# Every chunk of the input projection in two halves, S5 scans over 512 columns, and another head

**Trace summary.** How to read it: one execution, slowest core, us unless ns; L and a number is a source line. 1 busy time by engine, 2 the same in 40 slices (tenths; PEclk the granted TensorE clock), 3 DMA queues, 4 the chain that set the end, 5 groups by cost and what they waited for, 6 DMA issues and landing times.

```text
span 1412.7 us, 21557 instructions
## 1 busy us (share of the span) xinstructions
PE 1310.7 (93%) x8981; PEld 1022.8 (72%) x8981; DVE 756.8 (54%) x1254; ACT 376.9 (27%) x553; POOL 100.4 (7%) x116
## 2 busy tenths in 40 slices
PE   7999999999999999999999999999988999997674
PEld 5999999998788888799999985664634654653231
DVE  3889989898785385365674465112042123130227
ACT  3433333331110210353343354410012023022121
POOL 3750000000010100100100001000000000020000
PEclk9999999999999999999999999999999999998987
DMA  9444444444343633645654588999999899999993
GB/s 247 157 150 149 150 149 150 150 149 142 125 146 101 212 129 103 216 149 188 190 176 152 186 325 316 402 369 405 407 409 407 336 338 398 403 404 409 409 406 141
DMA packets 141342, 351.36 MB, mean 249 GB/s; under 512 B 21104, under 2 KB 22752, under 8 KB 141240
## 3 DMA queue, kind: packets, MB, share of 16 engines
q1 hardware_dynamic: 137432, 339.43, 66.1%
q0 software_dynamic: 3808, 10.50, 2.3%
HBM read 342.65 MB, written 7.18 MB: 248 GB/s over the span
## 4 chain that ended last, share of the span: by engine, by line
PE 71%; DVE 13%; DMA 9%; issue 3%; ACT 2%; SPq 1%; POOL 0%; DVEq 0%; ACTq 0%
PE bank L583 68%; DMA mslot<-in_w_exp_up 5%; DMA mslot<-in_w_exp_down 3%; DVE lo L1823 2%; DVE wA L1992 2%; ACT hi L1502 1%; PE bank L598 1%; DVE xpair L1998 1%; DVE wB L1999 1%; SPq L1332 1%; DVE atok L2653 1%; DVE xpair L2001 1%; DVE wA L2011 1%; DVE wB L2011 1%; DMA out<-Sf 0%
## 5 line engine op out<-in xcount | busy, mean ns | idle before, releaser
L1823 DVE TENSOR_TENSOR lo<-raw,hi 128x2048 fp32r<-128x2048 f32 x79 | 185.9, 2354 | 109.9 <-ACT hi L1502 109.5
L1502 ACT ACTIVATE hi<-raw 128x2048 fp32r<-128x2048 f32 x79 | 151.2, 1914 | 251.4 <-PE bank L583 251.4
L583 PE MATMUL bank<-XH,hi 128*128 128x264 f32 x704 | 205.5, 292 | 10.2 <-DVE lo L1823 6.0
L583 PE MATMUL bank<-XT,raw 128*128 128x264 f32 x896 | 212.5, 391 | 0.8 <-ACT GA L1599 0.8
L583 PE MATMUL bank<-XL,hi 128*128 128x264 f32 x704 | 201.3, 286 | 0.0
L583 PE MATMUL bank<-XH,lo 128*128 128x264 f32 x704 | 200.2, 284 | 0.0
L583 PEld LDWEIGHTS bank<-XT,raw 128*128 128x128 f32 x896 | 167.4, 191 | 32.0 <-issue 4.1
L583 PE MATMUL bank<-mslot,Xg 128*32 128x512 f32 (+1 forms) x1024 | 140.5, 636 | 30.5 <-DMA mslot<-in_w_exp_up 30.5
L583 PEld LDWEIGHTS bank<-XH,hi 128*128 128x128 f32 x704 | 133.6, 190 | 17.1 <-issue 8.7
L583 PEld LDWEIGHTS bank<-XL,hi 128*128 128x128 f32 x704 | 133.7, 190 | 0.0
L583 PEld LDWEIGHTS bank<-XH,lo 128*128 128x128 f32 x704 | 133.4, 189 | 0.0
(11 more groups left out here) (440 smaller groups left out, 2116.9 us busy)
## 6 DMA issues: line engine op xcount, KB each, us to landing
raw<-in_w_in SPq DMA_DIRECT2D x72, 1024.0 KB, 5.1
mslot<-in_w_exp_gate SPq DMA_DIRECT2D x128, 512.0 KB, 10.3
mslot<-in_w_exp_up SPq DMA_DIRECT2D x128, 512.0 KB, 12.0
mslot<-in_w_exp_down SPq DMA_DIRECT2D x60, 1024.0 KB, 14.0
raw<-in_w_out SPq DMA_DIRECT2D x16, 1024.0 KB, 5.0
mslot<-in_w_ple_gate SPq DMA_DIRECT2D x16, 1024.0 KB, 14.3
raw<-in_w_branch_b SPq DMA_DIRECT2D x8, 1024.0 KB, 5.0
raw<-in_w_branch_a SPq DMA_DIRECT2D x8, 1024.0 KB, 5.1
```

The costliest lines, as they stand in the source:

```text
L583: return nc.tensor.matmul(out, w, x, start=start, stop=stop)
L1502: nc.scalar.activation(hi[:, s % RH, :], raw[:, n % RD, :], ACT.Copy).then_inc(hi_done, 1)
L1823: v.tensor_tensor(lo[:, n % RD, :], raw[:, n % RD, :], hi[:, s % RH, :].bitcast(F32), ALU.subtract).then_inc(lo_done, 1)
```

**Timings so far.**

- time, median of 3 (lowest, highest): 1416.13 us (1415.57, 1417.81)
- span of the profiled execution: 1412.7 us
- busy TensorE, VectorE, ScalarE, GpSimd: 1310.7, 756.8, 376.9, 100.4 us
- first transpose; first weight product: at 5.92 us; at 23.23 us
- spacing of the first split products; from 28.6 us on: 0.22 us; 0.12 us
- masks for the samples, VectorE (`svblk`), 128x1024: 1.22 us each, 8 of them

**Computes.**

```python
z = x @ w_in                                   # (264, 2048) @ (2048, 9216)
u_a, q_b, f_b, i_b, g_b, gate_a, gate_b = jnp.split(z, SPLIT_POINTS, axis=-1)
y_a, ... = s5_mixer(u_a, ...)                  # diagonal complex scan over positions, 64 groups x 64 states
y_b, hg_new = hgrn2_mixer(q_b, f_b, i_b, g_b, lb, hg_s, gn_gain)   # gated recurrence, 8 heads of 128x128
merged = sigmoid(gate_a) * (y_a @ w_ba) + sigmoid(gate_b) * (y_b @ w_bb)
h = layer_norm(ALPHA * x + merged @ w_o, ln1_g, ln1_b)
x_new = layer_norm(ALPHA * h + hierarchical_moe(h) + sigmoid(h @ w_pg) * (p @ w_pp), ln2_g, ln2_b)
```

**Change tried.** Chunks 44 to 71 are split like the others, so XH and XL live through the whole projection: XH takes the place of XT, which is added up again from XH and XL afterwards, and the gates of branch B go into tiles that HGRN2 has finished with. The S5 steps are put at 1.15 chunks each from chunk 13 on. The eight scans of 128 columns of a pair become two of 512, with rows of decay factors that ScalarE fills, a zero in each row's first place, and the carried values added ahead of the second scan. The masks for the samples move from VectorE to ScalarE. In the head TensorE multiplies an all-ones tile 24 times, once after each pair of transposes and 8 times at the end; the samples are loaded as one 128x128 tile and transposed at once; VectorE subtracts XL straight from the bank, GpSimd takes no part; and chunk 0 goes through in two passes over its halves.

The core of the diff:

```diff
-    GA = at("GA", R_GAB, [P, KD, NT])
-    GB = at("GB", R_GAB + KD * NT * 4, [P, KD, NT])
-    XH = at("XH", R_GAB, [P, KD, NT], F32R)
-    XL = at("XL", R_GAB + KD * NT * 4, [P, KD, NT], F32R)
+    GA = at("GA", R_GAB + KD * NT * 4, [P, KD, NT])
+    GBL = at("GBL", router_at, [P, 4, NT])
+    assert router_at + 4 * NT * 4 <= sigtmp_at
+
+    def GB(J):
+
+        return (IV, FG, Q, GBL)[J // 4][:, J % 4, :]
+
+    def GB4(blk):
+
+        return (IV, FG, Q, GBL)[blk][:, 0:4, :]
+
+    XH = at("XH", R_XT, [P, KD, NT], F32R)
...
+    magz = at("magz", R_AR + 57344, [P, 2, 2, HALF])
+    onesz = at("onesz", R_AR + 59392, [P, HALF])
...
-            return 13 + 1.3 * tau if tau < 24 else 43.75 + 0.75 * (tau - 23)
+            return 13 + 1.15 * tau
...
+            def warm_up(n, b):
+                for _ in range(n):
+                    mm(bank[b][:, 0:128], ones[:, :], ones[:, :], True, True)
+
+            ring[:] = [0, 1, 2, 3, 4, 5, 6]
+            pe.wait_ge(s_ones, 1)
+            warm_up(24, 7)
...
+            nc.tensor.transpose(side("xs")[:, 0:128], xtok[:, 2, 0:128], ident[:, :]).then_inc(misc_ready, 1)
             for k in range(KD):
                 if k in (0, 4, 8):
-                    pe.wait_ge(s_x[k // 4], 48)
+                    pe.wait_ge(s_x[k // 4], 32)
                 b = side(("x", k))
-                for tt, (t0, tn) in enumerate(TOK):
+                for tt, (t0, tn) in enumerate(TOK[0:2]):
                     last = nc.tensor.transpose(b[:, t0:t0 + tn], xtok[0:tn, tt, k * 128:(k + 1) * 128],
                                                ident[0:tn, 0:tn])
                 last.then_inc(misc_ready, 1)
+                warm_up(1, 7)
...
+            warm_up(8, 3)
+
+            def first_chunk():
+
+                for half in range(2):
+                    pe.wait_ge((lo_first, lo_done)[half], 1)
+                    for m in range(4):
+                        for k in (2 * half, 2 * half + 1):
+                            cols = slice(k * 512 + m * 128, k * 512 + (m + 1) * 128)
+                            ins = mm3(bank[m][:, 0:NT], hi[:, 0, cols], lo[:, 0, cols], XH[:, k], XL[:, k],
+                                      k == 0, False)
+                ins.then_inc(chunk_used, 1)
...
-                        if xh is None:
-                            ins = mm(bank[m][:, 0:NT], raw[:, slot, cols], xraw[:, kx], first, stop)
-                        else:
-                            ins = mm3(bank[m][:, 0:NT], hi[:, hslot, cols], lo[:, slot, cols],
-                                      xh[:, kx], xl[:, kx], first, stop)
+                        ins = mm3(bank[m][:, 0:NT], hi[:, hslot, cols], lo[:, slot, cols],
+                                  xh[:, kx], xl[:, kx], first, stop)
...
-                if is_split(c):
-                    pe.wait_ge(lo_done, split_count(c) + 1)
-                    dense_chunk(c, c // 4, 4, c % 4, c % 4 == 3, XH, XL, None, c % RD, split_count(c) % RH,
-                                steps_of_quarter)
-                else:
-                    pe.wait_ge(landed[c % RD], 16 * (c // RD + 1))
-                    dense_chunk(c, c // 4, 4, c % 4, c % 4 == 3, None, None, XT, c % RD, 0, steps_of_quarter)
+                    for k in range(4 * c, 4 * c + 4):
+                        stored(("x", k))
+                if c == 0:
+                    first_chunk()
+                    continue
+                pe.wait_ge(lo_done, c + 1)
+                dense_chunk(c, c // 4, 4, c % 4, c % 4 == 3, XH, XL, c % RD, c % RH, steps_of_quarter)
...
-            for k in range(KD):
-                side_read(pool, ("x", k))
-                nc.gpsimd.tensor_tensor(XL[:, k, :], XT[:, k, :], XH[:, k, :].bitcast(F32),
-                                        ALU.subtract).then_inc(xt_done, 1)
...
+            b, read = side("xs")
+            nc.scalar.activation(XH[:, :, T:NT], b[:, 0:128].rearrange("p (s k) -> p k s", k=KD),
+                                 ACT.Copy).then_inc(xh_done, 1)
             for k in range(KD):
                 b, read = side(("x", k))
-                nc.scalar.activation(XH[:, k, :], b[:, 0:NT], ACT.Copy).then_inc(xh_done, 1)
-            act.wait_ge(landed[0], 16)
-            for half in range(2):
-                cs = slice(1024 * half, 1024 * (half + 1))
-                nc.scalar.activation(hi[:, 0, cs], raw[:, 0, cs], ACT.Copy).then_inc((hi_first, hi_done)[half], 1)
+                nc.scalar.activation(XH[:, k, 0:T], b[:, 0:T], ACT.Copy).then_inc(xh_done, 1)
+                if k == 12 or k == KD - 1:
+                    half = k // 15
+                    cs = slice(1024 * half, 1024 * (half + 1))
+                    act.wait_ge(landed[0], 16)
+                    nc.scalar.activation(hi[:, 0, cs], raw[:, 0, cs], ACT.Copy).then_inc((hi_first, hi_done)[half], 1)
...
             def high(n):
 
-                s = split_count(n)
                 act.wait_ge(landed[n % RD], 16 * (n // RD + 1))
-                if s >= RH:
-                    prev = n - RH if n - RH >= N_GLU or n < N_GLU else 4 * SPLIT_IN - RH + (n - N_GLU)
-                    act.wait_ge(chunk_used, prev + 1)
-                nc.scalar.activation(hi[:, s % RH, :], raw[:, n % RD, :], ACT.Copy).then_inc(hi_done, 1)
+                if n >= RH:
+                    act.wait_ge(chunk_used, n - RH + 1)
+                nc.scalar.activation(hi[:, n % RH, :], raw[:, n % RD, :], ACT.Copy).then_inc(hi_done, 1)
...
+            def spread(hg, hh):
+
+                if hh == 0:
+                    side_read(act, ("sv", hg))
+                else:
+                    act.wait_ge(misc_ready, misc["ou", hg, hh - 1, 1][0] + 1)
+                for s in range(NB):
+                    last = nc.scalar.activation(svblk[:, s, :], svq[:, hh * 128:(hh + 1) * 128].bitcast(F32),
+                                                ACT.Copy, scale=maskQ[:, s:s + 1])
+                last.then_inc(h_blk, 1)
...
+                for i in decay_at.get(c, []):
+                    if i == 0:
+                        act.wait_ge(s_ones, 2)
+                        side_read(act, "bus")
+                    else:
+                        act.wait_ge(xt_ready, 2 * i)
+                    for q in range(2):
+                        nc.scalar.activation(magz[:, q], onesz[:, :].unsqueeze(1).to_broadcast([P, 2, HALF]), ACT.Copy,
+                                             scale=mag[:, 2 * i + q:2 * i + q + 1]).then_inc(mag_ready, 1)
...
+                        if J == 5 * KW + KD:
+                            act.wait_ge(misc_ready, misc["sv", 0][0] + 1)
+                        if J == 5 * KW + KD + 4:
+                            act.wait_ge(h_new, HG)
+                        if J == 5 * KW + KD + 8:
+                            act.wait_ge(misc_ready, misc["os", 0, HG - 1][0] + 1)
+                        if J == 5 * KW + KD + 12:
+                            act.wait_ge(h_scread, 32)
                         dst = (U, Q, FG, IV, G)[z][:, j] if z < 5 else (
-                            GA[:, J - 5 * KW] if J < 5 * KW + KD else GB[:, J - 5 * KW - KD])
+                            GA[:, J - 5 * KW] if J < 5 * KW + KD else GB(J - 5 * KW - KD))
...
             def low(n):
 
-                s = split_count(n)
-                dve.wait_ge(hi_done, s + 1)
-                v.tensor_tensor(lo[:, n % RD, :], raw[:, n % RD, :], hi[:, s % RH, :].bitcast(F32),
+                dve.wait_ge(hi_done, n + 1)
+                v.tensor_tensor(lo[:, n % RD, :], raw[:, n % RD, :], hi[:, n % RH, :].bitcast(F32),
                                 ALU.subtract).then_inc(lo_done, 1)
 
             v.memset(ones[:, :], 1.0).then_inc(s_ones, 1)
-
+            link(v.memset(onesz[:, :], 1.0))
+            settle()
+            v.memset(onesz[:, 0:1], 0.0).then_inc(s_ones, 1)
+
+            b, read = side("xs")
+            dve.wait_ge(xh_done, 1)
+            v.tensor_tensor(XL[:, :, T:NT], b[:, 0:128].rearrange("p (s k) -> p k s", k=KD),
+                            XH[:, :, T:NT].bitcast(F32), ALU.subtract).then_inc(read, 1)
             for k in range(KD):
                 b, read = side(("x", k))
-                dve.wait_ge(xh_done, k + 1)
-                v.tensor_copy(XT[:, k, :], b[:, 0:NT]).then_inc(read, 1)
-            for half in range(2):
-                cs = slice(1024 * half, 1024 * (half + 1))
-                dve.wait_ge((hi_first, hi_done)[half], 1)
-                v.tensor_tensor(lo[:, 0, cs], raw[:, 0, cs], hi[:, 0, cs].bitcast(F32),
-                                ALU.subtract).then_inc((lo_first, lo_done)[half], 1)
+                dve.wait_ge(xh_done, k + 2)
+                v.tensor_tensor(XL[:, k, 0:T], b[:, 0:T], XH[:, k, 0:T].bitcast(F32), ALU.subtract).then_inc(read, 1)
+                if k == 13 or k == KD - 1:
+                    half = k // 15
+                    cs = slice(1024 * half, 1024 * (half + 1))
+                    dve.wait_ge((hi_first, hi_done)[half], 1)
```

(150 more changed lines are left out.)

**Estimate beforehand.** TensorE was taken to set the pace in the HGRN2 steps, VectorE to be the limit during the S5 scans. Gains of 48 + 5 us, less 10 for handshakes and 7 for S5, made about 36 us: 1380 us, range 1364 to 1400.

**Outcome.** The edit cost 1.8% of the run time.

The kernel became slower: 1443.96 us, median of four runs (1441.82 to 1445.09), beside 1416.97 us of the kernel before, a ratio of 1.0179 with a 95% interval of 1.0156 to 1.0202. The prediction was 1380 us, range 1364 to 1400; the time lies 44 us above the range. The profiled execution took 1441.82 us, its span is 1440.0 us, 27.3 us longer than that of before.

The account below looks back on a forecast made before the run.

Parts of the forecast that it names:

- New waits: HGRN2 steps, where TensorE and VectorE hand work to each other: 10 us taken off the gain.
- The rival: HGRN2 steps: VectorE's chain ends last, 41 us land on the path, about 1421 us; chance of slower 0.03.
- Splitting: 28 chunks of 16 products, split instead of whole: 0.107 us saved on each, 48 us of TensorE.
- The S5 stretch: While S5 scans run, VectorE is already the limit, 45.7 of 50 us; no gain expected.
- the saved scan time: S5 scans on VectorE: two of 512 replace eight per pair, saving 13 us over 16 pairs, paying for added subtractions.
- The 7 us: Taken off the summed gain for the S5 stretch, where nothing was expected.
- The head: Start of the kernel: a clock already raised and an earlier second half of chunk 0 bring some 5 us.

**Why the prediction was wrong.**

**The main cause.** From chunk 50 on, VectorE's program has the subtraction for the next chunk ahead of the HGRN2 steps of the current one. The subtraction waits for ScalarE's rounding, the rounding waits until TensorE has left the chunk before, because there are two `hi` buffers, and TensorE waits in the current chunk for the steps that stand behind the subtraction. VectorE sat in that wait for 58.7 us in all, and TensorE's idle time in the HGRN2 stretch rose from 3.4 us of 213 to 41.6 us of 243. With the wait alone taken away (the rounding left out, an operation of its shape in its place, the same work on every engine) the kernel took 1416.6 us beside 1419.0 us of the kernel before on the same chip, a ratio of 0.999 and not 1.0179: 1.9% of the time, 27 us, hung on it. With the subtraction behind the first HGRN2 step of a chunk and not ahead of it, and nothing else changed, the ratio was 1.0069. No run had a third `hi` buffer, so whether that would lift the wait isn't shown. The Trainium skill, "PSUM — Partial Sum Buffer", section "Engine vs sequencer instructions", says that the queues of ScalarE and VectorE are strictly first in, first out; the trace agrees, with the step that makes `kk` held from 385.4 us, when VectorE fell idle, to 398 us.

**New waits, put at 10 us.** The prediction had TensorE set the pace in the HGRN2 steps, with VectorE little more than half busy, and took 10 us off for new waits. This is the step that failed. It put engines' busy shares, a full TensorE and a half empty VectorE, in the place of the order in which they hand work to each other. I took VectorE's idle time for room; in the kernel before no subtraction stood in its program there, so it could run its first HGRN2 step, which makes `kk`, while TensorE was still in the chunk ahead. New waits cost TensorE 38.2 us of idle time (41.6 less 3.4) and not 10; of that, 21.0 us went with the wait (41.6 less 20.6), and 17.2 us stayed.

**The rival.** The prediction's strongest way to the other side, that VectorE's chain ends last in the HGRN2 steps and the time is about 1421 us, named the right place and side with the wrong reason. It priced VectorE's work. With the wait gone, taking the 48 us of subtractions out as well brought only about 2 us (1412.92 us beside 1417.28 us of before), so work was not the matter there; and the rival left out the idle TensorE's clock.

**The clock, which no step counted.** Around TensorE's longest waits the granted clock fell, to 0.66 in the 10 us from 394 us on and again from 514 us on, and over the stretch it was 0.93 and not 0.99. With the wait taken away it was 0.97, and TensorE was busy 7.6 us less with the same products. Behind the 6.4 us wait for `kk`, in the 10 us with a granted clock of 0.66, 16 products of 128x128 by 128 took 3.59 us; in the next 10 us, with a granted clock of 1.00, 16 of the same shape took 1.95 us. The Trainium skill, "TensorE: Matmul & The Clock Gate", section "HAM oscillation — how this bites in real kernels", describes a kernel whose waits for data throttle TensorE, so that the products behind each wait run at half the clock. The rows agree, with 3.59 us beside 1.95 us; no run separates what the clock cost in all from the waits.

**Splitting, put at 0.107 us a product and 48 us in all.** The size of a split product was right: after, from 700 to 750 us, 415 products fill 50 us, 0.1205 us each, as predicted from before. Little of the saving was left in the HGRN2 stretch. At 0.107 us a product 22 chunks would save 37.7 us. With the wait gone, TensorE was busy 193.9 us there, and 216.5 us with the same 22 chunks whole, 22.7 us less; but it idled 20.6 us in place of 6.5, and the stretch was only 8.5 us shorter. What it still waited for were chains of VectorE and ScalarE between two small products: `rr`, the norm's factors, with 7.8 us, `vtok`, an eviction by ScalarE, with 5.0 us, `kk` with 3.7 us. With the chunks whole they were 3.2, 0.3 and 1.3 us. That a chunk's shortening is what uncovers them is a reading of these rows; no run moved the steps apart.

**The S5 stretch, where nothing was to be gained or lost.** The prediction let the saved scan time, 13 us, pay for the added subtractions. This failed too. It priced eight scans by their mean durations, 3.5 us a pair, but they overlap: all scans of the 16 pairs take 47.7 us of VectorE before, 3.0 us a pair. The merged scans and the carried values take 44.9 us after, 2.8 us a pair, so 2.8 us are saved and not 13. Against that stand seven more subtractions beside the S5 steps, for chunks 44 to 50, 16.0 us. From the subtraction for chunk 14 to TensorE's products with the last pair VectorE was busy 242.3 of 267.8 us before and 252.1 of 267.6 us after. The time is the same, but with the new spacing the last S5 step stands in chunk 48 and not 49, and 22 chunks are left for the HGRN2 stretch and not 21. With these 22 put back to whole products, 10.1 us a chunk as before, the kernel took 1423.95 us beside 1419.0 us: even without the loss in the HGRN2 stretch the rest of the change was no gain. The 7 us that the prediction took off for this stretch were too few by its own sum, as seven of the 28 chunks lie there, 7 x 16 x 0.107 = 12 us. And the row by which it held VectorE for the limit there, 45.7 of 50 us from 150 to 200 us, has TensorE busy for 49.8 us as well. No run varied the spacing of the S5 steps alone.

**The head, put at some 5 us.** About right: ScalarE's rounding of chunk 2 begins at 27.73 us and not at 31.75 us, 4.0 us earlier, and TensorE's first weight products run at 0.12 us spacing and not at 0.22 us.

**The account.** The HGRN2 stretch is entered 3 us earlier, with a chunk more to do, and takes 243 us for 22 chunks where it took 213 us for 21. That makes 30 us more there and 27 us at the end: about 10 us for the chunk that the S5 stretch no longer takes, about 20 us for splitting the 22 chunks. The wait on VectorE is less than half of the 64 us between the predicted 1380 us and the measured time. Without it the kernel took 0.999 of the time before, where 0.975 was predicted: the other 35 us or so are gain that didn't come. The rows show the waits that stayed, 17.2 us, and the chunk moved out of the S5 stretch, about 10 us; no run took these two apart from each other.

**What to carry to other kernels.**

An engine that is half idle has room only for work that it can do when it is idle; look at what the new work waits for, and at what stands behind it in that engine's program. If it waits, over other engines, for the consumer to move on, and the consumer waits for something behind it, both engines idle in turn and neither is full. And when a stretch is made shorter, hand-overs that were timed in shares of it get less time too; here that is a reading of the waits that were left, not shown by a run. Small operations that overlap are priced by what a row of them takes together, not by their mean duration.

**What the runs showed that I had not expected.**

- VectorE's scan costs about twice what an elementwise operation does for each further column: (1225 - 406) / 384 = 2.1 ns from 128 to 512 columns, against (688 - 425) / 256 = 1.0 ns for an elementwise operation from 256 to 512. So merging four scans into one saves little: four of 128 columns take 1.37 us together, as they overlap, and one of 512 takes 1.225 us. The Trainium skill, "DVE: opcode table, instruction layouts, handler registers and perf-mode slots", section "Datapath and trigger behaviour", says that the built-in scan runs at half throughput; the rows agree.
- Moving a mask to the idle ScalarE took 64 operations of 0.39 us, 25 us, for eight of 1.22 us, and made no difference in this kernel: a ratio of 1.0174 with the masks on VectorE against 1.0179.
